# Pages of cached stick-breaking values: from the sync engine's queue to GpSimd's, in a hybrid decoder step

## The chip, the cores and the metric

The kernel runs on one core of a Trainium2 chip. The metric is the device time of one launch in microseconds (us). Three runs of the kernel before gave 1613.6, 1618.1 and 1619.06 us, median 1618.1.

## What is computed

One step of a one-layer decoder serves two groups at once: a prompt of 1024 tokens, and 8 samples of one token each, whose past (1024 positions) lies in a paged cache. Per layer there are six heads of forgetting attention (a softmax, "fox" below), six heads of stick-breaking attention ("sb"), a linear recurrence, an output projection, and a gated feed-forward part. What the change touches is the last line of the two attentions for the 8 samples: cached values, found through a page table, summed with weights that are ready by then.

```python
def gather_pages(pool, page_table):
    g = pool[page_table]                      # (8 samples, 8 pages) of 128 rows x 6 heads x 64
    return g.reshape(g.shape[0], g.shape[1] * g.shape[2], *g.shape[3:])

# forgetting attention
p = jax.nn.softmax(jnp.where(mask, s, -jnp.inf), axis=-1)
return jnp.einsum('bhqk,bkhd->bqhd', p.astype(v.dtype), v)
# stick-breaking attention
w = jnp.where(mask, jnp.exp(jax.nn.log_sigmoid(z) + tail), 0.0)
return jnp.einsum('bhqk,bkhd->bqhd', w.astype(v.dtype), v)
```

## The kernel before

The five engines have programs of their own, written out by hand, that meet at semaphores. SyncE (SP) issues most loads. The program has three stretches: input projections (to about 340 us), prompt attention with the sample attention woven into it (to about 590 us), and output projection and feed-forward (the rest).

In the attention stretch the order is fixed by a list of steps `g` (lines 364 to 450). TensorE does in each step, in this order: the transposes of an earlier unit's probabilities (`turn`, L1945), one sample job from the table `BEFORE`, the prompt scores (L1923 to L1932), in some steps the 24 matmuls of an input projection (L1867), the prompt values (L1963), and one sample job from the table `AFTER`. A step with the 24 matmuls is called a long step here, one without them a short step.

The values of the samples are 16 sets for fox and 16 for sb (`NSET`). Set n holds one page of each of four samples: four pages of 128 rows and 384 numbers, 192 KB each. Job `fv n` (BEFORE) multiplies the four fox pages with their weights, job `sv n` (AFTER) the four sb pages; both are `values_products` (L1967 to L1983, eight instructions at L1976). All jobs write one PSUM bank, `ps_dense`, so each waits (L1987) until VectorE has emptied it of the job before (`take_set`, L1044 and L1046). For fox, VectorE does this in `decode_step`, for sb in `take_after`, which stands between the scans of `break_stick` (L915) and the products that follow them (L920).

Each kind has one buffer of four pages: `k_page[:, 0]` for fox, `k_page[:, 1]` for sb. So set n+1 of a kind may be loaded only when TensorE has used set n. The loads come from SP (`v_pages`, L603 to L615): for each n it waits for job `fv n-1`, issues four fox loads, reads the four page numbers of the next set into registers (`pages_of`, L581), waits for job `sv n-1`, and issues four sb loads. The same registers serve both kinds. Semaphore `s_kl[kind]` counts the landings, and TensorE waits for it at L1974.

GpSimd (POOL) has little to do there. At the start it loads the 64 pages of log forget gates, 3 KB each, through its own queue (L723 to L727), then sets two tiles for the prompt (L730, L731), and next works on the output projection, at 770 us (L736).

Of the kernel before, what the change touches and what calls it, by code (L numbers as in the profile page):

```python
# [10 lines left out]
ds = bass.ds  # L11
# [3 lines left out]
def hybrid_step(nc, i, o):  # L15

    SEQ, D = i["x_prompt"].shape[1:]
    NB = i["x_sample"].shape[0]
# [7 lines left out]
    W = H * HD  # L26
# [5 lines left out]
    NPG = i["page_table"].shape[1]  # L32
    NPOOL = i["cache_fox_k"].shape[1]
# [11 lines left out]
    with ExitStack() as ctx:  # L45
# [3 lines left out]
        def sem(name):  # L49
            return ctx.enter_context(nc.semaphore(name))  # L50

        def sems(name, n):
            return [sem(f"{name}{k}") for k in range(n)]
# [33 lines left out]
        table = sbA("table", [1, NB * NPG], I32)  # L87
# [38 lines left out]
        k_page = sbA("k_page", [P, 2, NPG // 2, W + 1])  # L126
# [123 lines left out]
        s_pm = sem("s_pm")  # L250
# [3 lines left out]
        s_sq = sem("s_sq")  # L254
        s_kf = sems("s_kf", 2)
        s_kl = sems("s_kl", 2)
        s_ql = sem("s_ql")
        s_km = sem("s_km")
        t_m = sem("t_m")
# [173 lines left out]
        NSET = 2 * NPG  # L433
# [10 lines left out]
        JOB = {u: u for u in range(PRE)}  # L444
# [58 lines left out]
        def chunk_of(n):  # L503
            return KT // 2 * (n // KT) + n % (KT // 2), n // (KT // 2) % 2

        block = ctx.enter_context(nc.Block())

        ADA1 = 2 * KT * P // 512
# [16 lines left out]
        vpools = (i["cache_fox_v"][0].rearrange("n t h d -> n t (h d)"),  # L525
                  i["cache_sb_v"][0].rearrange("n t h d -> n t (h d)"))
# [3 lines left out]
        def _(sp):  # L530
# [21 lines left out]
            for h in range(2):  # L552
                t = slice(h * TT // 2, (h + 1) * TT // 2)
# [26 lines left out]
            def pages_of(first, step):  # L580
                return [sp.value_load(table[0:1, ds(first + x * step, 1)], min_val=0, max_val=NPOOL - 1) for x in range(4)]  # L581

            def page_load(pool, half, x, page):
                sp.dma_start(k_page[:, half, x, 0:W], pool[ds(page, 1)].rearrange("a t w -> (a t) w")).then_inc(s_kl[half], 16)  # L584
# [12 lines left out]
                        row = sq_scr[ds(b, 1), kind * W:kind * W + W].to_broadcast([P, W])  # L597
                        sp.dma_start(q_row[:], row).then_inc(s_ql, 16)

            def v_pages_of(n):  # L600
                return pages_of(n // NPG * 4 * NPG + n % NPG, NPG)

            def v_pages(n, pages):  # L603

                following = None
                for kind in range(2):
                    if n:
                        sp.wait_ge(s_pm, JOB[("fv%d", "sv%d")[kind] % (n - 1)] + 1)
                    else:
                        sp.wait_ge(s_kf[kind], 2 * NB + 1)  # L610
                    for x in range(4):
                        page_load(vpools[kind], kind, x, pages[x])
                    if kind == 0 and n + 1 < NSET:
                        following = v_pages_of(n + 1)
                return following  # L615

            for b in range(2):
                k_pages(b, 0)
# [10 lines left out]
            for kind in range(2):  # L629
                with sp.Fori(0 if kind else 2, NB) as b:  # L630
                    k_pages(b, kind)
            pages = v_pages_of(0)
            for n in range(NSET):
                pages = v_pages(n, pages)

# [12 lines left out]
            for t in range(NP2):  # L648
                n = SEQ if t < NP2 - 1 else SEQ // 2
# [52 lines left out]
        @block.gpsimd  # L702
        def _(pool):
            nc.gpsimd.memset(ident[:], 0.0).then_inc(s_idz, 1)
            pool.wait_ge(s_idz, 1)
            nc.gpsimd.affine_select(out=ident[:], in_=ident[:], compare_op=ALU.not_equal, fill=1.0, base=0,
                                    pattern=[[-1, P]], channel_multiplier=1).then_inc(s_ident, 1)

            nc.gpsimd.memset(mask_f[:], 0.0)
            nc.gpsimd.memset(ones_w[:], 1.0)  # L710
            nc.gpsimd.memset(tri[:], 1.0)
            nc.gpsimd.memset(ones[:], 1.0).then_inc(s_const, 1)
            pool.wait_ge(s_const, 1)
            nc.gpsimd.affine_select(out=mask_f[:, 0], in_=mask_f[:, 0], compare_op=ALU.is_ge, fill=-1e30, base=0,
                                    pattern=[[-1, P]], channel_multiplier=1)
            nc.gpsimd.affine_select(out=tri[:], in_=tri[:], compare_op=ALU.is_ge, fill=0.0, base=-1,
                                    pattern=[[-1, P]], channel_multiplier=1)
            nc.gpsimd.affine_select(out=mask_f[:, 1], in_=mask_f[:, 1], compare_op=ALU.is_ge, fill=-1e30, base=-1,
                                    pattern=[[-1, P]], channel_multiplier=1).then_inc(s_const, 1)

            pool.wait_ge(s_tab, 16)
            pool.wait_ge(s_vt, 3)
            with pool.Fori(0, NB) as b:  # L723
                for p in range(NPG):
                    page = pool.value_load(table[0:1, ds(b * NPG + p, 1)], min_val=0, max_val=NPOOL - 1)
                    pool.dma_start(lf_pages[:, p, ds(b, 1), :].rearrange("p a h -> p (a h)"),
                                   i["cache_fox_logf"][0][ds(page, 1)].rearrange("a t h -> (a t) h")).then_inc(s_lf, 16)  # L727

            pool.wait_ge(s_amm, ADA_N)
            nc.gpsimd.memset(f_rq[:].bitcast(F32), -1.0)  # L730
            nc.gpsimd.memset(f_rk[:].bitcast(F32), 1.0).then_inc(s_fz, 1)  # L731

            for n in range(3 * KT):
                a, b = SPANS[n // KT][0], min(SPANS[n // KT][1], SEQ)
                pool.wait_ge(n_hi, n + 1)
                nc.gpsimd.tensor_tensor(acts_lo[:, n % KT, a:b], h2_full[:, n % 2, 0:b - a], acts_hi[:, n % KT, a:b].bitcast(F32), ALU.subtract).then_inc(n_lo, 1)  # L736

            pool.wait_ge(y_b, 48)
            for n, tt in enumerate(ORDER):
                rows = P if tt < TT else NB  # L740
                pool.wait_ge(y_g, n + 1)
                nc.gpsimd.tensor_tensor(y_tile[n % 3][0:rows], y_tile[n % 3][0:rows], ln2b[0:rows], ALU.add).then_inc(y_o, 1)
# [1037 lines left out]
        def _(pe):  # L1780
# [186 lines left out]
            def values_products(kind, n):  # L1967

                bg, p = n // NPG, n % NPG
                cols = W + 1 - kind  # L1970
                if n == 0:
                    pe.wait_ge(d_a, (2, 5)[kind])
                own = kind == 0 and p == NPG - 1
                pe.wait_ge(s_kl[kind], 64 * (2 * NB + n + 1))  # L1974
                for x in range(4):
                    last = nc.tensor.matmul(ps_dense[32 * x:32 * x + H, 0:cols], scores[:, kind, p, 4 * bg + x], k_page[:, kind, x, 0:cols],  # L1976
                                            start=True, stop=not own)
                if own:
                    for x in range(4):
                        b = 4 * bg + x  # L1980
                        last = nc.tensor.matmul(ps_dense[32 * x:32 * x + H, 0:cols], d_self[:, b * H:b * H + H], smp_rows[0:NB, 0:cols],
                                                start=False, stop=True)
                return last  # L1983
# [46 lines left out]
            for u in range(PRE):  # L2030
# [7 lines left out]
                if u - 1 in ADA_AFTER:  # L2038
                    n = ADA1 + ADA_AFTER[u - 1]
# [239 lines left out]
```

## Time and profile before

| what | value |
|---|---|
| median of three runs | 1618.1 us |
| the profiled execution, its own time | 1616.15 us |
| its span, first to last instruction | 1614.5 us |
| mean granted TensorE clock | 0.958 of full |
| TensorE (PE) busy | 1490.1 us, 92% |
| VectorE (DVE) busy | 855.0 us, 53% |
| ScalarE (ACT) busy | 387.9 us, 24% |
| GpSimd (POOL) busy | 83.1 us, 5% |
| moved by DMA | 159.95 MB, mean 99 GB/s |

The busy shares say which engine works, not which one holds the end: that is read from the chain of waits and, stretch by stretch, from what TensorE sat idle for. Register work, waits and the issuing of DMAs are not counted as busy. SPq, ACTq and POOLq are the queues of instructions on which SyncE, ScalarE and GpSimd issue them. The time to landing runs from the issue to the last byte.

### The profile page before, as it was taken

Reading aid. Unit: us, or ns where it says so; the run is one execution under the profiler, and the core shown is the slowest. Engines: PE = TensorE matmul, PEld = TensorE weight load, DVE = VectorE, ACT = ScalarE, POOL = GpSimd, SP = SyncE. Lnnn points to the kernel's source line nnn. Section 1 sums busy time; section 2 is a strip of 40 time slices with the busy share of each in tenths; the row PEclk is TensorE's granted clock in tenths of the full one; section 3 lists DMA queues with packets and bytes.
Section 4 is the critical chain, followed back from the end, with each engine's and each line's share of the span. In section 5 each row is a group of like instructions: output and inputs, shape, how many; then the busy total and the mean of one; then the engine's idle time right before and its main releaser. Section 6 shows DMA issues by size and latency. Waiting matters only on the chain.

```text
span 1614.5 us, 25674 instructions
## 1 busy us (share of the span) xinstructions
PE 1490.1 (92%) x9800; PEld 1332.1 (83%) x9800; DVE 855.0 (53%) x1287; ACT 387.9 (24%) x631; POOL 83.1 (5%) x113
## 2 busy tenths in 40 slices
PE   6999998798877999779899999999999999999894
PEld 3878786675554778579889999999999999999894
DVE  3316887984454556572455444444544445444556
ACT  2212333343432455711352110000100000011022
POOL 0341000000000000000230000000000000000014
PEclk8999999799987999889999999999999999999997
DMA  9775753654764111431111111211012111211212
GB/s 342 246 248 145 211 160 108 191 153 138 221 190 148 46 34 41 156 109 51 39 47 58 39 39 42 64 43 48 29 49 66 39 42 33 69 40 46 61 40 92
DMA packets 178106, 159.95 MB, mean 99 GB/s; under 512 B 12267, under 2 KB 158327, under 8 KB 178018
## 3 DMA queue, kind: packets, MB, share of 16 engines
q1 hardware_dynamic: 145412, 141.15, 27.8%
q10 hardware_dynamic: 30566, 17.50, 3.8%
q8 instruction: 54, 0.88, 0.2%
q0 software_dynamic: 2048, 0.20, 0.2%
q14 instruction: 26, 0.21, 0.0%
HBM read 142.25 MB, written 13.79 MB: 97 GB/s over the span
## 4 chain that ended last, share of the span: by engine, by line
PE 77%; DVE 9%; issue 4%; ACT 3%; DMA 3%; SPq 3%; ACTq 0%; POOLq 0%; POOL 0%; DVEq 0%
PE ps L2089 42%; PE ps L1867 13%; PE ps L2097 8%; PE ps L1923 3%; PE ps L1963 2%; PE ps L1945 2%; PE ps L1976 1%; SPq L584 1%; DVE k_page L825 1%; PE ps L1790 1%; PE ps L2148 1%; SPq L581 1%; DVE ln_st L1190 1%; DMA k_page<-in_cache_fox_v 1%; PE ps L1932 1%
## 5 line engine op out<-in xcount | busy, mean ns | idle before, releaser
L2089 PE MATMUL ps<-acts_lo,w_hi 128*128 128x344 f32 x1008 | 213.9, 320 | 0.0
L2089 PE MATMUL ps<-acts_hi,w_hi 128*128 128x344 f32 x1008 | 213.8, 320 | 0.0
L2089 PE MATMUL ps<-acts_hi,w_lo 128*128 128x344 f32 x1008 | 212.8, 319 | 0.0
L1867 PE MATMUL ps<-acts_hi,w_hi 128*128 128x344 f32 (+1 forms) x552 | 188.2, 341 | 13.9 <-DVE scores L1002 5.9
L1867 PE MATMUL ps<-acts_lo,w_hi 128*128 128x344 f32 (+1 forms) x552 | 181.1, 328 | 0.0
L1867 PE MATMUL ps<-acts_hi,w_lo 128*128 128x344 f32 (+1 forms) x552 | 180.8, 328 | 0.0
L1131 DVE CAST w_hi<-w_raw 128x1024 fp32r<-128x1024 f32 x72 | 49.7, 691 | 235.7 <-PE ps L2089 226.8
L2089 PEld LDWEIGHTS ps<-acts_lo,w_hi 128*128 128x128 f32 x1008 | 170.6, 189 | 0.0
L2089 PEld LDWEIGHTS ps<-acts_hi,w_hi 128*128 128x128 f32 x1008 | 169.7, 188 | 0.0
L2089 PEld LDWEIGHTS ps<-acts_hi,w_lo 128*128 128x128 f32 x1008 | 167.9, 188 | 0.0
L1867 PEld LDWEIGHTS ps<-acts_hi,w_hi 128*128 128x128 f32 (+1 forms) x552 | 106.1, 192 | 33.8 <-issue 25.2
L1759 ACT ACTIVATE ffn_cols<-ps 128x10 f32 x22 | 4.0, 181 | 447.3 <-PE ps L2089 447.3
L1867 PEld LDWEIGHTS ps<-acts_lo,w_hi 128*128 128x128 f32 (+1 forms) x552 | 106.0, 192 | 1.5
L1867 PEld LDWEIGHTS ps<-acts_hi,w_lo 128*128 128x128 f32 (+1 forms) x552 | 105.6, 191 | 1.7
L915 DVE TENSOR_TENSOR_SCAN stick<-stick,ones 128x128 f32<-128x128 f32 (+7 forms) x48 | 62.6, 1345 | 73.4 <-ACT stick L1640 73.4
L1133 DVE TENSOR_TENSOR w_lo<-w_raw,w_hi 128x1024 fp32r<-128x1024 f32 x72 | 88.6, 1230 | 2.5
L2089 PE MATMUL ps<-g_lo,w_hi 128*128 128x344 f32 x408 | 86.5, 320 | 0.0
L2089 PE MATMUL ps<-g_hi,w_hi 128*128 128x344 f32 x408 | 86.4, 320 | 0.0
L2089 PE MATMUL ps<-g_hi,w_lo 128*128 128x344 f32 x408 | 86.2, 319 | 0.0
L1945 PEld LDWEIGHTS ps<-ident,pr 128*128 128x128 f32 x432 | 50.5, 148 | 35.7 <-issue 27.3
L1945 PE MATMUL ps<-ident,pr 128*128 128x128 f32 x432 | 66.2, 293 | 14.6 <-ACT w_raw L1615 8.3
L1615 ACT ACTIVATE w_raw<-ps 128x1024 f32<-128x1024 f32 (+2 forms) x72 | 58.3, 810 | 75.1 <-PE ps L1945 73.2
(327 smaller groups left out, 2399.6 us busy)
## 6 DMA issues: line engine op xcount, KB each, us to landing
w_ada<-in_w_ada SPq DMA_DIRECT2D x12, 2048.0 KB, 9.0
w_raw<-in_w_up SPq DMA_DIRECT2D x44, 512.0 KB, 3.8
k_page<-in_cache_fox_k SPq DMA_DIRECT2D x64, 192.0 KB, 2.9
k_page<-in_cache_sb_k SPq DMA_DIRECT2D x64, 192.0 KB, 2.9
k_page<-in_cache_fox_v SPq DMA_DIRECT2D x64, 192.0 KB, 3.4
k_page<-in_cache_sb_v SPq DMA_DIRECT2D x64, 192.0 KB, 2.9
w_raw<-in_w_in ACTq DMA_DIRECT2D x15, 512.0 KB, 5.0
w_raw<-in_w_down SPq DMA_DIRECT2D x16, 384.0 KB, 3.4
```

Source lines behind the costliest of these rows:

```text
L581: return [sp.value_load(table[0:1, ds(first + x * step, 1)], min_val=0, max_val=NPOOL - 1) for x in range(4)]
L584: sp.dma_start(k_page[:, half, x, 0:W], pool[ds(page, 1)].rearrange("a t w -> (a t) w")).then_inc(s_kl[half], 16)
L915: V.tensor_tensor_scan(left, left, ones[:].to_broadcast([P, nk]), 1.0, ALU.mult, ALU.mult).then_inc(b_s, 1)
L1131: V.tensor_copy(hi, w_raw[:, slot, 0:nk]).then_inc(g_wh, 1)
L1133: V.tensor_tensor(lo, w_raw[:, slot, 0:nk], hi.bitcast(F32), ALU.subtract).then_inc(g_ws, 1)
L1615: A.activation(pt[:, u % 2, :, 0:n], psT[:, :, 0:n], ACT.Copy).then_inc(t_e, 1)
L1867: last = nc.tensor.matmul(bank[0:cols, 0:CH], w[:, n % 2, k, 0:cols], a[:, k, c * CH:(c + 1) * CH], start=k == 0 and w is w_hi and a is ac ...
L1923: last = nc.tensor.matmul(bank[:, hd, 0:n], qT[r, t, rows], kT[r, t % 2, keys], start=True, stop=not fox and not diag)
L1945: last = nc.tensor.transpose(psT[:, hd, b * P:b * P + P], pr[:, halves(u)[hd], b * P:b * P + P], ident[:])
L1963: last = nc.tensor.matmul(ps_val[r, qb % 4 * P:qb % 4 * P + P], tok[:, t % 2, kb, r], pt[:, u % 2, hd, b * P:b * P + P], start=kb == 0, st ...
L2089: last = nc.tensor.matmul(proj_ps[half][:, c, 0:CH], w[:, half, k], a[:, k, c * CH:(c + 1) * CH], start=k == 0 and w is w_hi and a is hi, ...
L2097: last = nc.tensor.matmul(dst[:, 0:span[1] - span[0]], w, act[:, k, span[0]:span[1]], start=k == 0 and w is hi and act is a[0], stop=k == ...
```

## The change

SP now waits for and issues the fox values alone. GpSimd, behind its two memsets, goes through all 16 sets of sb values: it reads the four page numbers, waits for job `sv n-1`, and issues four loads on its own queue, which add to a new semaphore `s_vl`. TensorE waits for that one in the sb jobs. What is loaded, where to, and every matmul stay as they are.

```diff
+        s_vl = sem("s_vl")
...
+        def v_first(n):
+            return n // NPG * 4 * NPG + n % NPG
...
-            def v_pages_of(n):
-                return pages_of(n // NPG * 4 * NPG + n % NPG, NPG)
-
             def v_pages(n, pages):
 
-                following = None
-                for kind in range(2):
-                    if n:
-                        sp.wait_ge(s_pm, JOB[("fv%d", "sv%d")[kind] % (n - 1)] + 1)
-                    else:
-                        sp.wait_ge(s_kf[kind], 2 * NB + 1)
-                    for x in range(4):
-                        page_load(vpools[kind], kind, x, pages[x])
-                    if kind == 0 and n + 1 < NSET:
-                        following = v_pages_of(n + 1)
-                return following
+                if n:
+                    sp.wait_ge(s_pm, JOB["fv%d" % (n - 1)] + 1)
+                else:
+                    sp.wait_ge(s_kf[0], 2 * NB + 1)
+                for x in range(4):
+                    page_load(vpools[0], 0, x, pages[x])
+                if n + 1 < NSET:
+                    return pages_of(v_first(n + 1), NPG)
...
             nc.gpsimd.memset(f_rk[:].bitcast(F32), 1.0).then_inc(s_fz, 1)
+
+            for n in range(NSET):
+                pages = [pool.value_load(table[0:1, ds(v_first(n) + x * NPG, 1)], min_val=0, max_val=NPOOL - 1) for x in range(4)]
+                if n:
+                    pool.wait_ge(s_pm, JOB["sv%d" % (n - 1)] + 1)
+                else:
+                    pool.wait_ge(s_kf[1], 2 * NB + 1)
+                for x in range(4):
+                    pool.dma_start(k_page[:, 1, x, 0:W], vpools[1][ds(pages[x], 1)].rearrange("a t w -> (a t) w")).then_inc(s_vl, 16)
...
-                pe.wait_ge(s_kl[kind], 64 * (2 * NB + n + 1))
+                if kind:
+                    pe.wait_ge(s_vl, 64 * (n + 1))
+                else:
+                    pe.wait_ge(s_kl[0], 64 * (2 * NB + n + 1))
```

The order on SP before, at one turn of the value loads (TENSOR_LOAD reads a page number from the table, ISA is register work, `s_pm` counts TensorE's jobs):

```order
L584 DMA k_page<-in_cache_sb_v 128x384 [waits s_pm]
L584 DMA k_page<-in_cache_sb_v 128x384 x3
L584 ISA [waits s_pm]
L584 DMA k_page<-in_cache_fox_v 128x384
L584 ISA
L581 TENSOR_LOAD table
L581 ISA x2
```

In the change the sb rows are gone from SP; the fox loads are followed by the page numbers and then by the next fox wait.

The order on GpSimd in the change, at the head of the moved loads (L728 is L730 of before):

```order
L728 MEMSET f_rq 128x1024 [waits s_amm]
L729 MEMSET f_rk 128x1024
L732 TENSOR_LOAD table
L732 ISA x2
L738 ISA [waits s_kf1]
L738 DMA k_page<-in_cache_sb_v 128x384
L738 ISA
```

The four page numbers stand ahead of the wait, so behind it there are only four pairs of register work and issue. In the later sets the wait is for `s_pm`.

## Rows read from the trace of the kernel before

**Rows 1.** The chain that ended last, shares of the span by engine.
```profile
PE 77%; DVE 9%; issue 4%; ACT 3%; DMA 3%; SPq 3%; ACTq 0%; POOLq 0%; POOL 0%; DVEq 0%
```
**Rows 2.** TensorE's waits, 380 to 530 us: us in total, times, longest us.
```profile
PE ps L1976 <- DMA k_page<-in_cache_sb_v: 12.2, 6, 3.2
...
PE ps L1976 <- DMA k_page<-in_cache_fox_v: 1.1, 3, 0.5
```
**Rows 3.** SP's timeline: start us, us for all four issues, what.
```profile
388.48 1.76 SPq L584 DMA_DIRECT2D k_page<-in_cache_sb_v  x4
...
405.53 1.76 SPq L584 DMA_DIRECT2D k_page<-in_cache_sb_v  x4
...
422.25 1.76 SPq L584 DMA_DIRECT2D k_page<-in_cache_sb_v  x4
...
469.97 2.87 SPq L584 DMA_DIRECT2D k_page<-in_cache_sb_v  x4
473.03 1.89 SPq L584 DMA_DIRECT2D k_page<-in_cache_fox_v  x4
...
488.59 2.66 SPq L584 DMA_DIRECT2D k_page<-in_cache_sb_v  x4
```
**Rows 4.** TensorE's timeline, sb and fox jobs; in brackets the idle time before.
```profile
394.49 0.95 PE L1976 MATMUL ps<-k_page,scores 128*6 128x384 f32 x8 [2.32 <-DMA k_page<-in_cache_sb_v]
...
410.50 0.83 PE L1976 MATMUL ps<-k_page,scores 128*6 128x384 f32 x8 [0.79 <-DMA k_page<-in_cache_sb_v]
...
427.62 0.83 PE L1976 MATMUL ps<-k_page,scores 128*6 128x384 f32 x8 [1.83 <-DMA k_page<-in_cache_sb_v]
...
429.67 0.83 PE L1976 MATMUL ps<-k_page,scores 128*6 128x385 f32 x8 [0.20 <-DMA k_page<-in_cache_fox_v]
...
476.36 0.91 PE L1976 MATMUL ps<-k_page,scores 128*6 128x384 f32 x8 [2.64 <-DMA k_page<-in_cache_sb_v]
...
478.40 1.47 PE L1976 MATMUL ps<-k_page,scores 128*6 128x385 f32 x8 [0.51 <-DMA k_page<-in_cache_fox_v]
...
495.05 1.46 PE L1976 MATMUL ps<-k_page,scores 128*6 128x384 f32 x8 [3.15 <-DMA k_page<-in_cache_sb_v]
...
497.99 1.47 PE L1976 MATMUL ps<-k_page,scores 128*6 128x385 f32 x8 [0.42 <-DMA k_page<-in_cache_fox_v]
...
513.82 0.83 PE L1976 MATMUL ps<-k_page,scores 128*6 128x384 f32 x8 [1.51 <-DMA k_page<-in_cache_sb_v]
```
**Rows 5.** GpSimd's gate loads, L726: ns min/median/max, landing, and three of the timeline.
```profile
L726 POOLq MOVE d_acc<-in_cache_fox_logf x64: 29/29/38, 43.3 to 128.1; - x64
L726 POOL DMA_DIRECT2D d_acc<-in_cache_fox_logf x64: 537/537/929, 44.0 to 128.7; - x64
...
DMA to landing us min/median/max: 1.8/3.4/6.0
...
93.90 0.93 POOL L726 DMA_DIRECT2D d_acc<-in_cache_fox_logf  x1 [0.84 <-issue]
...
127.37 0.54 POOL L726 DMA_DIRECT2D d_acc<-in_cache_fox_logf  x1 [0.74 <-issue]
128.66 0.54 POOL L726 DMA_DIRECT2D d_acc<-in_cache_fox_logf  x1 [0.75 <-issue]
```
**Rows 6.** VectorE's timeline: two casts of weights, two emptyings after an sb job.
```profile
94.03 0.69 DVE L781 CAST w_hi<-w_raw 128x1024 fp32r<-128x1024 f32 x1
...
410.58 0.69 DVE L781 CAST w_hi<-w_raw 128x1024 fp32r<-128x1024 f32 x1
...
412.45 0.55 DVE L1046 TENSOR_TENSOR d_acc<-d_acc,ps 128x384 f32<-128x384 f32 x1
...
518.12 0.53 DVE L1046 TENSOR_TENSOR d_acc<-d_acc,ps 128x384 f32<-128x384 f32 x1
```
**Rows 7.** Two windows: us, PE, PEld, DVE, ACT, POOL busy, PEclk, DMA share, GB/s.
```profile
422.00:430.00 8.00, 5.97 (x59) 3.35 (x58) 4.19 (x9) 2.60 (x4) 0.00 (x0) 1.00 0.70 220
476.00:480.00 4.00, 3.13 (x20) 0.79 (x22) 3.76 (x5) 0.39 (x1) 0.00 (x0) 0.62 0.74 242
```

More of the change, by code:

```diff
@@ L631, in _ @@
                     k_pages(b, kind)
-            pages = v_pages_of(0)
+            pages = pages_of(v_first(0), NPG)
             for n in range(NSET):
```

## The prediction

> **What bounds the kernel now.** I read the chain of waits first: 77% of it is TensorE [rows 1], and GpSimd has no share. A change to loads can only matter where TensorE stands still for them. TensorE's waits between 380 and 530 us show that: 12.2 us in 6 waits for sb pages, 1.1 us in 3 waits for fox pages [rows 2]. The two timelines then say where. All six waits lie in short steps, since a long step has the 24 matmuls of a projection between two sb jobs. One short step looks like this: job sv ends, SP starts the next four sb issues at 405.53 us and has them out in 1.76 us [rows 3], and TensorE starts the next sv at 410.50 after 0.79 us idle [rows 4]. So a set is ready 4.97 us after its first issue. For the first five waits, in order of time, this is 6.0, 5.0, 5.4, 6.4 and 6.5 us [rows 3, 4]. Four issues of 1.76 us and 0.33 us each put 0.48 us between starts, the last at 1.43 us; its landing takes the other 3.5 to 4 us. What decides is therefore the time from the end of one sv to its next four pages, not the order of waits on SP.
>
> **The change, part by part.** *Taken from SP:* the sb wait and 64 issues. The fox issues stood behind the sb issues. Where SP was quick this cost them almost nothing, since the sb issues are over before the next fv ends. Twice it was slow: 2.87 and 2.66 us for four [rows 3], so fox pages left about 1.1 and 0.9 us later than they could. The fox waits behind them are 0.51 and 0.42 us [rows 4], but they follow an sb job that waited itself; fox earlier gives nothing while sb is late. I count 0, and at most those 0.9 us together.
>
> *Added on GpSimd:* per set four page reads, ahead of the wait and so hidden in the steps, and four issues behind it. No large load stands on this queue before, so the price comes from the gate loads, which also write 128 partitions. From MOVE (128.1 in the first row) to the start of the recorded issue (128.66) there are about 0.6 us, then 0.54 us of generation [rows 5]. SP's issue needs no such start. The first sb load thus leaves 0.6 us later. Between two issues the bounds are 0.54 us (the recorded part alone) and 1.29 us (127.37 to 128.66, with a page read between, [rows 5]). If the 0.6 us of the sequencer runs beside the generation of the load before, 0.65 us are left; without overlap 1.1 us. I take 0.75, nearer the first, since a page read fell away. Three spacings of 0.75 instead of 0.48 make 0.8. With 0.6 that is **1.4 us later** for every sb set. Bounds: 0.6 (the data, not the issues, set the pace) and 3.0 us (0.6 plus three times 0.81). The landing I take as SP's; the gate loads land in 3.4 us in the median but in 1.8 at best [rows 5], which is the room for a gain.
>
> *What of 1.4 us reaches the end.* In long steps nothing. In the six short ones:
> - 394.49: all of it, 1.4.
> - 410.50: ends at 411.33, but VectorE empties it only at 412.45 [rows 6], slack 1.1: 0.3 is left.
> - 427.62: the fv behind it waited 0.20 for fox anyway [rows 4]: 1.2.
> - 476.36: now ends at 478.7; with an emptying of 0.55 the next fv starts at 479.2 instead of 478.40: 0.8.
> - 495.05: likewise 498.5 or 498.6 instead of 497.99: 0.6.
> - 513.82: ends at 514.65, emptied at 518.12 behind scans [rows 6], slack 3.4: 0.
>
> Sum 4.3 us. **The clock** adds to it: around the wait of 2.64 us the granted clock is 0.62 over 4 us, around that of 1.83 us it stays 1.00 [rows 7]; 0.62 is a mix of 1.2 and 2.4 GHz. The wait at 427.62 would grow to 3.2 us. I add one such fall, 4 x 0.38 = 1.5 us; bounds 0 and two (the wait at 410.50 grows to 2.2). Total **+5.8 us**.
>
> *A rule against the change.* The gate load at 93.90 took 0.93 instead of 0.54 us, and a cast on VectorE ran from 94.03 to 94.72 [rows 5, 6]: the generation ended 0.11 us behind the cast. In the value stretch the cast at 410.58 begins some 5 us after the trigger, when that set's issues (2.9 + 0.5 us) are out, so I price this at 0; four issues each met by a cast would cost 4 x 0.39 = 1.6 us more. The Trainium skill, "SBUF — State Buffer", section "SBUF: two separate sides", says that GpSimd cannot write descriptors while VectorE runs a copy in a mode that takes both ports. By that rule, the trace agrees. By it the sum would change only if the issues met such an operation, and there would be 1.6 us on such a set.
>
> **The rivals.** *A, no change that can be measured.* The issues are hidden by the data: in a short step the DMA engines are 70% busy at 220 GB/s [rows 7], and four pages of 0.79 MB take 3.6 us at that rate, most of what follows the first issue. Then only the first 0.6 us counts: 0.6 at 394.49, 0.4 at 427.62, 0 elsewhere, no new fall of the clock: +1.0 us. For it speaks that DMA share; against it, that the last of SP's issues already lands 3.5 us after its start, as long as an unhurried load.
>
> *B, much slower: two queues share the same engines.* On SP's queue the sb pages go first, the fox pages follow 1.9 us later. From two queues they would be served in turn: at 1.9 us some 0.42 MB of sb are moved and 1.7 us are left, which at half rate become 3.4. So sb is 1.4 + 1.7 = 3.1 us later, and 3.1 + 2.0 + 2.9 + 2.5 + 2.3 + 0 = 12.8 us reach the end, with two falls of the clock +15.8. It decides once fox issues go out before the sb set is down, which is so in each short step. For it speaks the 70% share; against, that fox issues reach the engines late too. The Trainium skill, "DMA: Bandwidth & Descriptors", section "Issuing engines are not separate DMA queues", says that loads from any engine run on the same 16 DMA engines and interleave, and that a second issuer saves only issue time. No row here shows GpSimd's queue beside a full one.
>
> *C, faster: GpSimd's loads are down sooner.* With issues 0.54 apart and the best landing of its rows, 1.8 us, plus 0.8 for the 192 KB (at 242 GB/s, [rows 7]) a set is ready 0.6 + 1.6 + 2.6 = 4.8 us after the trigger. Against 6.0, 5.0, 5.4, 6.4 and 6.5 us that gives 1.2 + 0.2 + 0 (fox binds at 429.67) + 1.1 + 1.2 = 3.7 us, where fox, freed of SP's slow issues, comes 1.1 and 0.9 us earlier too, and two falls of the clock less, 3.0: -6.7 us. The point at which it turns is 5 us from trigger to ready. The 12.2 us of sb waits are what it lives on; against it stands the median landing of 3.4 us for only 3 KB.
>
> **How the numbers follow.** The profiled execution took 1616.15 us, 1.95 under the median of 1618.1; its sum is 1616.15 + 5.8 = 1622.0, and for the median of the runs I add the same 5.8: 1623.9. A measurement of this kernel tells about 0.3%, 4.85 us, from no change. Chances: the forecast 0.34, A 0.32, B 0.15, C 0.19. The forecast's own range, from one-third of the slacks used up to 3.0 us per set and two falls of the clock, is 1621 to 1632; it ends mostly above 1623. Faster by over 0.3% holds most of C: 0.17. Within 0.3% are A, the rest of C and a part of the forecast: 0.39. Slower 0.44. The range 1612 to 1632 leaves out the lower half of C and most of B.
>
> **What would show it.** In the trace of the changed kernel the last of four GpSimd issues should begin about 2.9 us after the end of the sv before, and the sb waits of TensorE should grow from 12.2 to about 19 us in 6 or 7 waits, the fox waits stay near 1. The windows around 429 and 432 us should show a clock under 1.00. Spacings above 1 us, or landings beyond 4 us, mean a worse result; sb waits under 12.2 us mean C. If the sb waits grow as said and the time does not, the slack on VectorE was larger than I took it.

## The result: 6.1 us slower, and where in the trace they lie

The changed kernel took 1624.58 us in the median of its 20 runs (1617.82 to 1631.01), the kernel before 1618.7 us in 20 runs beside them (1608.49 to 1628.0). The ratio is 1.0038, 95% interval 1.0025 to 1.0052: some 6.1 us slower, 4.0 to 8.4. The profiled execution took 1623.83 us with a span of 1622.2, which is 7.68 us over the profiled execution of before; the mean granted clock is 0.958 in both.

The page of the changed kernel: engine shares of the chain that ended last, which answers to [rows 1].
```profile
PE 78%; DVE 8%; issue 4%; DMA 3%; ACT 3%; SPq 1%; ACTq 0%; POOLq 0%; POOL 0%; DVEq 0%
```
SP's queue fell from 3% to 1% of the chain and GpSimd's stands at 0%. Read alone, that line would make the change a small success. It is not one, since the share of TensorE went up by what the waits inside TensorE's part cost.

TensorE's waits between 379 and 545 us (us in total, times, longest), to be held against [rows 2]:
```profile
PE ps L1986 <- DMA k_page<-in_cache_sb_v: 26.1, 7, 5.9
PE ps L1986 <- DVE d_acc L1051: 2.8, 1, 2.8
PE ps L2027 <- DVE d_acc L1053: 1.4, 1, 1.4
PE ps L1986 <- DVE d_acc L1053: 0.3, 1, 0.3
```
And the other waits of the kernel before, from the same view over 379 to 530 us:
```profile
PE ps L1976 <- DVE d_acc L1046: 4.5, 3, 3.3
PE ps L1976 <- DVE d_acc L1044: 2.8, 1, 2.8
PE ps L2017 <- DVE d_acc L1046: 2.4, 1, 2.4
...
PE ps L1976 <- ACT kT L1493: 1.0, 1, 1.0
```
The sb waits more than doubled, by 13.9 us. But the waits for VectorE fell from 9.7 to 4.5 us, the 1.1 us of fox waits are gone, and 1.0 us for ScalarE too: 7.3 us of other waits were taken over by the sb wait that now comes ahead of them. What is left, 6.6 us, is about the size of the slowdown. To see it as time, take the same piece of work in both kernels, from the start of the first sb job to the start of the last. First before, then the change (window, us, TensorE busy, granted clock, DMA share, GB/s):
```profile
387.59:526.48 138.89, 114.48 (x835) 68.34 (x833) 64.86 (x98) 45.26 (x66) 0.00 (x0) 0.88 0.60 187
```
```profile
389.13:533.72 144.59, 115.06 (x834) 66.83 (x832) 64.90 (x98) 45.30 (x66) 32.54 (x60) 0.87 0.57 180
```
The stretch is 5.7 us longer: TensorE's time outside matmuls went from 24.4 to 29.5 us (+5.1) and its busy time rose by 0.6 us at a clock of 0.87 instead of 0.88. The first job starts 1.54 us later than before; that is no part of the change, since in the repeat below it starts at 385.07 us, earlier than either. Of the 7.68 us between the two profiled executions 0.4 us are left for all the rest of the program.

GpSimd's timeline (start, us for the issues, how many, idle before); five of its groups:
```profile
390.64 2.31 POOL L738 DMA_DIRECT2D k_page<-in_cache_sb_v  x4 [27.95 <-PE ps L1986]
...
410.86 2.31 POOL L738 DMA_DIRECT2D k_page<-in_cache_sb_v  x4 [7.93 <-PE ps L1986]
...
499.23 0.54 POOL L738 DMA_DIRECT2D k_page<-in_cache_sb_v  x1 [7.16 <-PE ps L1986]
501.43 1.73 POOL L738 DMA_DIRECT2D k_page<-in_cache_sb_v  x3 [1.66 <-issue]
...
519.75 2.65 POOL L738 DMA_DIRECT2D k_page<-in_cache_sb_v  x4 [7.44 <-PE ps L1986]
```
TensorE's timeline of the changed kernel, sb jobs (two whose end is the trigger, then four that wait):
```profile
389.13 0.83 PE L1986 MATMUL ps<-k_page,scores 128*6 128x384 f32 x8
...
398.49 1.47 PE L1986 MATMUL ps<-k_page,scores 128*6 128x384 f32 x8 [4.78 <-DMA k_page<-in_cache_sb_v]
...
409.35 0.83 PE L1986 MATMUL ps<-k_page,scores 128*6 128x384 f32 x8
...
417.74 1.46 PE L1986 MATMUL ps<-k_page,scores 128*6 128x384 f32 x8 [3.33 <-DMA k_page<-in_cache_sb_v]
...
507.86 1.46 PE L1986 MATMUL ps<-k_page,scores 128*6 128x384 f32 x8 [5.95 <-DMA k_page<-in_cache_sb_v]
...
526.31 1.46 PE L1986 MATMUL ps<-k_page,scores 128*6 128x384 f32 x8 [3.44 <-DMA k_page<-in_cache_sb_v]
```
**How to read the two together.** The sb job at 389.13 ends at 389.96. GpSimd's first recorded issue begins at 390.64, 0.68 us later; SP's began 0.06 us after it (387.59 + 0.83 = 388.42, and 388.48 in [rows 3]). Four issues last 2.31 us with 0.54 us each, so starts are (2.31 - 0.54) / 3 = 0.59 us apart (SP: 0.48), and the last begins 2.45 us after the job. SP's fox loads now begin at 391.96, 0.45 us before GpSimd's last sb load of this set; in the kernel before they began after it (390.43 against 389.91). Then the next sb job starts at 398.49, 8.5 us after the end of the one before. Over the six short steps this time was 6.1, 5.0, 5.4, 6.5, 6.5 and 5.3 us before, and is 8.5, 7.6, 6.9, 7.2, 9.3 and 7.2 us now: 2.0 us more in the mean. Only 0.62 + 3 x 0.11 = 0.95 us of that is the issuing, and 1.66 us in one set is a gap on GpSimd between its first and second load at 499.23. Spread over the six, the gap is 0.28 us. The rest, about 0.75 us per set, is landing.

The two issuing lines by duration (ns min/median/max), in the changed kernel:
```profile
L588 SPq DMA_DIRECT2D k_page<-in_cache_fox_v x64: 332/333/342, 354.9 to 522.6; - x64
...
L738 POOL DMA_DIRECT2D k_page<-in_cache_sb_v x64: 536/536/876, 360.4 to 530.2; - x64
```
And SP's line in the kernel before:
```profile
L584 SPq DMA_DIRECT2D k_page<-in_cache_fox_v x64: 332/333/2080, 353.3 to 512.1; - x64
...
L584 SPq DMA_DIRECT2D k_page<-in_cache_sb_v x64: 332/381/1490, 359.3 to 516.1; - x64
```
In this trace SP's slow issues are gone. The prediction counted such a gain at 0, and it stays at 0: no wait for fox pages was of any size before. It is not certain either that the change removed them, since in fox_late and delay below, where SP also issues fox pages alone, the longest take 1778 and 1387 ns.

### The profile page after: what moved, and what is told of

The parts are those of the page before. It is cut to its first block, busy times and chain, and to the rows that moved or that the text cites. A ratio compares the mean times of both kernels' runs of the same rounds, so it can differ in the third digit from the quotient of the medians.

```text
span 1622.2 us, 25930 instructions
## 1 busy us (share of the span) xinstructions
PE 1493.7 (92%) x9800; PEld 1331.4 (82%) x9800; DVE 855.8 (53%) x1287; ACT 387.4 (24%) x631; POOL 117.7 (7%) x177
## 4 chain that ended last, share of the span: by engine, by line
PE 78%; DVE 8%; issue 4%; DMA 3%; ACT 3%; SPq 1%; ACTq 0%; POOLq 0%; POOL 0%; DVEq 0%
PE ps L2099 41%; PE ps L1874 14%; PE ps L2107 8%; PE ps L1930 3%; PE ps L1952 2%; DMA k_page<-in_cache_sb_v 2%; PE ps L1970 2%; PE ps L1986 2%; PE ps L1797 1%; DVE k_page L832 1%; PE ps L2158 1%; DVE scores L834 1%; DVE ln_st L1197 1%; PE ps L1910 1%; PE ps L1803 1%
## 5 line engine op out<-in xcount | busy, mean ns | idle before, releaser
L1952 PE MATMUL ps<-ident,pr 128*128 128x128 f32 x432 | 69.6, 303 | 13.0 <-ACT w_raw L1622 8.3
```

The lines of the kernel that those rows point to most:

```text
L1952: last = nc.tensor.transpose(psT[:, hd, b * P:b * P + P], pr[:, halves(u)[hd], b * P:b * P + P], ident[:])
```

## The experiments

Every ratio is against runs of the kernel before on the same chip; it compares runs made side by side and can differ a little from the quotient of two medians. "Ready" is, in each trace, the time from the first recorded sb issue to the start of the sb job that waits for it.

### Is it GpSimd, or the second queue? Both kernels without the fox pages

The fox sets 1 to 15 are not loaded in either of these two, so that sb has the DMA engines almost to itself. (The jobs still run, on the pages of set 0.)

sp_alone, in the kernel before:
```diff
                 for kind in range(2):
+                    if n and kind == 0:
+                        if n + 1 < NSET:
+                            following = v_pages_of(n + 1)
+                        continue
...
-                pe.wait_ge(s_kl[kind], 64 * (2 * NB + n + 1))
+                pe.wait_ge(s_kl[kind], 64 * (2 * NB + (n if kind else 0) + 1))
```


> The kernel before, with the fox sets 1 to 15 not loaded (their jobs multiply the pages of set 0; the work on TensorE is the same). SP's queue then carries the sb loads alone in the value stretch. If sb pages go first on one queue anyway, an sb set is ready 4.9 to 5.3 us after its first issue as before, the fox waits (1.1 us) go, and the time is 0 to 3 us under before. If the fox pages of the set before had been in the way of sb, sb is ready in about 4.3 us and the time is 4 to 8 us under before.

pool_alone, in the changed kernel:
```diff
                 if n:
-                    sp.wait_ge(s_pm, JOB["fv%d" % (n - 1)] + 1)
+                    return
...
-                    pe.wait_ge(s_kl[0], 64 * (2 * NB + n + 1))
+                    pe.wait_ge(s_kl[0], 64 * (2 * NB + 1))
```


> The changed kernel, with the fox sets 1 to 15 not loaded. GpSimd's queue is then the only full one. Theory 'shared engines' (the landing of the last sb page grew by about 1 us because fox pages are served in between from the other queue): an sb set is ready about 5.9 us after the end of the sv before (0.65 start, 1.77 for three spacings, 3.5 landing), against 6.7 to 9.2 in the changed kernel; time 1 to 3 us over before. Theory 'slow path' (a load issued by GpSimd lands later even alone): ready in 6.9 us or more, time 4 to 6 us over before.

sp_alone took 1611.32 us, ratio 0.9972 [0.9956, 0.9989], 4.5 us under the kernel before where I had expected at most 3; pool_alone 1617.93 us, 0.9998 [0.9975, 1.002]. TensorE's waits for sb pages, and the first job that waits, in sp_alone:
```profile
PE ps L1980 <- DMA k_page<-in_cache_sb_v: 9.2, 6, 2.7
```
```profile
399.24 1.47 PE L1980 MATMUL ps<-k_page,scores 128*6 128x384 f32 x8 [1.51 <-DMA k_page<-in_cache_sb_v]
```
The same in pool_alone, with GpSimd's issues between them:
```profile
PE ps L1983 <- DMA k_page<-in_cache_sb_v: 15.7, 7, 4.6
```
```profile
389.39 2.31 POOL L735 DMA_DIRECT2D k_page<-in_cache_sb_v  x4 [27.88 <-PE ps L1983]
```
```profile
394.69 0.91 PE L1983 MATMUL ps<-k_page,scores 128*6 128x384 f32 x8 [2.23 <-DMA k_page<-in_cache_sb_v]
```
On a free path GpSimd's sets are ready 5.30, 5.25, 4.89, 5.01, 5.22 and 5.16 us after their first issue (7.34 in the set with the gap); SP's, in sp_alone, are ready 5.05 us after it (394.19 to 399.24), then 4.89, 4.98, 5.27, 5.86 and 4.45 us. So there is nothing slow in a load that GpSimd issued. In the changed kernel, with fox pages under way, the same figure is 7.85, 6.88, 6.21, 6.02, 6.49, 8.63 (gap) and 6.56 us, 1.5 us more in the mean of those without the gap. Two things follow. First, what is left of the change without fox pages, the later issues, costs 0.26% by the two ratios, about 4 us; their intervals overlap a little, so this is a size and no proof. From the start of the first sb job to that of the last the two profiled executions differ by 6.1 us (first sp_alone, then pool_alone):
```profile
393.15:527.32 134.17, 111.27 (x835) 66.68 (x833) 64.66 (x98) 45.17 (x66) 0.00 (x0) 0.90 0.37 111
```
```profile
387.88:528.18 140.30, 115.16 (x835) 69.31 (x833) 64.86 (x98) 45.52 (x66) 32.53 (x60) 0.88 0.34 106
```
The last issue of a set is only 0.7 us later here, since SP itself is slower in sp_alone than before: it begins 0.21 us after the job and spaces its issues by 0.52 us. The second thing: the late landings come only when fox pages are there.

### Fox pages sent after the sb pages: fox_late

The changed kernel, with SP holding each fox set until the sb set before it is down.
```diff
                     sp.wait_ge(s_pm, JOB["fv%d" % (n - 1)] + 1)
+                    sp.wait_ge(s_vl, 64 * n)
```


> The changed kernel, but SP waits with a fox set until the sb set of the job before has landed. Nothing then moves beside an sb set but ScalarE's transfers. 'Shared engines': sb sets are ready 5.2 us after the first GpSimd issue, as where no fox pages were loaded (6.0 to 8.6 in the change), the sb waits fall from 26 to about 16 us. The fox sets leave 4 us later in short steps and are waited for: 15 us or more of fox waits, time 8 to 16 us over before. If the sb landings stay above 6 us, it was not the fox pages that slowed them.

1641.7 us, ratio 1.0156 [1.012, 1.0191]. GpSimd's first issues, TensorE's next two jobs, and its waits over the value stretch (379 to 560 us; the profiled execution took 1653.2 us, so these sums are rather high):
```profile
394.49 2.31 POOL L739 DMA_DIRECT2D k_page<-in_cache_sb_v  x4 [29.35 <-PE ps L1987]
```
```profile
400.04 1.47 PE L1987 MATMUL ps<-k_page,scores 128*6 128x384 f32 x8 [2.50 <-DMA k_page<-in_cache_sb_v]
406.93 1.47 PE L1987 MATMUL ps<-k_page,scores 128*6 128x385 f32 x8 [4.38 <-DMA k_page<-in_cache_fox_v]
```
```profile
PE ps L1987 <- DMA k_page<-in_cache_fox_v: 24.4, 6, 5.8
PE ps L1987 <- DMA k_page<-in_cache_sb_v: 15.5, 7, 4.7
```
The sb sets are ready after 5.55, 4.98, 5.15, 4.67, 4.95, 7.40 (gap) and 5.24 us, as in pool_alone, though all fox pages are loaded. With the same issuing engine, the same queue and the same amount of data, only the fox pages' place in time is another. This shows that it was the fox pages of the other queue, sent at the same time, that slowed the sb landings. The Trainium skill, "DMA: Bandwidth & Descriptors", section "Queues, rings and completion order", says that a DMA engine takes turns between the queues that have work for it. By that rule, these landings agree. As a remedy it is worse than the illness, since the fox jobs then wait 24.4 us; I had expected 8 to 16 us of loss and it was 25.

### Lateness alone, on one queue: sp_late

The kernel before, with two page reads between SP's sb wait and its sb issues. Nothing goes to GpSimd.
```diff
                         sp.wait_ge(s_kf[kind], 2 * NB + 1)
+                    if kind:
+                        for x in range(2):
+                            sp.value_load(table[0:1, ds(n, 1)], min_val=0, max_val=NPOOL - 1)
                     for x in range(4):
```


> The kernel before, all loads on SP, with two more page reads (0.43 us each) between the sb wait and the first sb issue. sb pages leave 0.9 us later, close to the 1.0 us by which GpSimd is later, and stay ahead of the fox pages on one queue; fox issues move 0.9 us too. 'Late issue suffices': sb sets are ready 0.9 us later, the sb waits grow by 4 to 6 us (to about 17), the time by 4 to 7 us, as much as the change. If the change owes half or more to the second queue: the time grows by 2 to 4 us, the sb waits stay well under the 26 us of the change.

1622.65 us, ratio 1.0044 [1.0024, 1.0065]: +7.1 us, as much as the change within the intervals. SP's sb issues behind the first job, that job and the next, TensorE's waits, and the whole stretch:
```profile
386.07 1.76 SPq L584 DMA_DIRECT2D k_page<-in_cache_sb_v  x4
```
```profile
384.02 0.83 PE L1979 MATMUL ps<-k_page,scores 128*6 128x384 f32 x8
...
392.04 0.98 PE L1979 MATMUL ps<-k_page,scores 128*6 128x384 f32 x8 [3.44 <-DMA k_page<-in_cache_sb_v]
```
```profile
PE ps L1979 <- DMA k_page<-in_cache_sb_v: 19.3, 7, 3.9
```
```profile
384.02:529.36 145.34, 118.31 (x834) 69.91 (x832) 65.14 (x98) 45.41 (x66) 0.00 (x0) 0.85 0.57 179
```
The first issue is 1.2 us behind the end of the job instead of 0.06, so it is 1.16 us later and not 0.9 as I had expected, and the fox issues behind it are later too. The sb waits rise to 19.3 us, which is what I had forecast for the change. The stretch is 6.5 us longer than before, of which 2.6 us are time outside matmuls and 3.8 us slower matmuls: the granted clock is 0.85 over the stretch, a mix of 1.2 and 2.4 GHz, against 0.88. So a late issue by itself, on SP and on one queue, is enough for a slowdown of this size. It doesn't prove that the change's 6 us are made of the same parts: there the clock gave 0.6 us and the waits 5.1.

### Both kinds on GpSimd's queue: both_pool

GpSimd issues fox and sb in the order that SP had; SP issues no value page. The second queue goes. I had meant the issue price of the change to stay, and in part it does not, as the trace shows.
```diff
-            for n in range(NSET):
-                pages = v_pages(n, pages)
...
+            for n in range(NSET):
+                for kind in range(2):
+                    if n:
+                        pool.wait_ge(s_pm, JOB[("fv%d", "sv%d")[kind] % (n - 1)] + 1)
...
+                    for x in range(4):
+                        pool.dma_start(k_page[:, kind, x, 0:W], ...).then_inc(s_vl[kind], 16)
```


> Both kinds of value pages on GpSimd's queue, in SP's old order. Nothing is interleaved from a second queue, every issue is GpSimd's. 'Shared engines': the last sb page lands again 3.5 to 3.9 us after its issue, an sb set is ready about 6 us after the sv before; the fox set behind it is late by issue alone; time 3 to 5 us over before, less than the change. 'Slow path': landings stay 4.5 us or more, sb ready after 7 us, time 8 us or more over before.

1620.56 us, ratio 1.0037 [1.0018, 1.0056]. TensorE's waits, the first sb job and the next, which waits, and GpSimd's issues:
```profile
PE ps L1987 <- DMA k_page<-in_cache_sb_v: 12.6, 7, 2.7
PE ps L1987 <- DMA k_page<-in_cache_fox_v: 5.6, 4, 1.6
```
```profile
386.24 0.83 PE L1987 MATMUL ps<-k_page,scores 128*6 128x384 f32 x8
...
393.03 0.83 PE L1987 MATMUL ps<-k_page,scores 128*6 128x384 f32 x8 [2.21 <-DMA k_page<-in_cache_sb_v]
```
```profile
387.40 2.12 POOL L739 DMA_DIRECT2D k_page<-in_cache_sb_v  x4 [4.59 <-PE ps L1987]
...
426.99 0.54 POOL L739 DMA_DIRECT2D k_page<-in_cache_fox_v  x1
429.19 1.73 POOL L739 DMA_DIRECT2D k_page<-in_cache_fox_v  x3 [1.66 <-issue]
```
Ready falls back to 5.63, 5.40, 5.04, 5.12, 5.39, 5.70 and 5.31 us: in one queue the sb pages have the engines first again. The sb waits halve against the change, and the median time is the same as the change's within the intervals. That does not tell what the longer landings cost, because three other things differ. The fox pages now wait for GpSimd too, and their waits rise from 1.1 to 5.6 us. The profiled execution was the fastest of its runs (1614.73 us, 5.8 under their median), so its waits are rather low. And the sb issues are cheaper than in the change: the first begins 0.33 us after the job (387.07 to 387.40) and not 0.68, and the four are 0.53 us apart and not 0.59, so the last begins after 1.9 us instead of 2.45.

The trace has one difference that goes with the earlier start. In the change the register move (MOVE) that belongs to the first load comes behind the wait (390.1 us, for the issue at 390.64), in both_pool it is done ahead of it (384.4 us, for the issue at 387.40). SP's traces have the same pair: move ahead of the wait in the kernel before (385.9, start 0.06 us after the job), behind it in sp_alone and mirror (start 0.21 us after). So some 0.35 of the 0.62 us of GpSimd's later start may belong to the order of its instructions and not to GpSimd. No run changes that order alone, so this is not shown.

### The kinds exchanged: mirror

Fox on GpSimd, sb on SP; otherwise the changed kernel.
```diff
+                    pool.wait_ge(s_pm, JOB["fv%d" % (n - 1)] + 1)
...
+                for x in range(4):
+                    pool.dma_start(k_page[:, 0, x, 0:W], vpools[0][ds(pages[x], 1)].rearrange("a t w -> (a t) w")).then_inc(s_vl, 16)
```


> The change with the kinds swapped: fox values on GpSimd's queue, sb values stay on SP. Theory 'late issue' (only the 1.0 us of later issue counts, for the kind that TensorE needs first): sb ready as before, fox 1 us later, which short steps mostly hide; time 0 to 2 us over before. Theory 'shared engines': the sb pages are slowed although SP issues them, ready 1 us later than before; time 3 to 6 us over before. Theory 'slow path': fox pages become the ones waited for, sb waits stay at 12 us, fox waits grow from 1 to 8 us or more.

1621.11 us, ratio 1.0025 [1.001, 1.004]. In TensorE's waits the loss has moved to the kind whose pages are late:
```profile
PE ps L1986 <- DMA k_page<-in_cache_sb_v: 12.8, 7, 4.6
PE ps L1986 <- DMA k_page<-in_cache_fox_v: 10.2, 4, 4.7
```
Slower than before again, though sb, with the larger waits, stayed on SP. (SP's first sb issue begins 0.21 us after the job here.) Either kind is late when it goes to GpSimd, and the two intervals don't tell the two apart. The waits are those that I had expected for the "slow path", which pool_alone excludes, and the sb sets were not slowed as expected for "shared engines": five of SP's sets were ready 4.6 to 5.0 us after their first issue. This agrees with the order of the issues, which that expectation left out: GpSimd's fox loads begin only at 390.61 us, when all four sb loads of the set are out (the last at 389.9). Two sb sets took 6.3 and 7.8 us, behind slow issues of 2.46 and 3.10 us for four.

### One more microsecond: delay

The changed kernel, with two page reads between GpSimd's wait and its issues.
```diff
                     pool.wait_ge(s_kf[1], 2 * NB + 1)
+                for x in range(2):
+                    pool.value_load(table[0:1, ds(v_first(n), 1)], min_val=0, max_val=NPOOL - 1)
                 for x in range(4):
```


> The changed kernel with two more page reads on GpSimd between the wait and the first issue. A page read took 0.5 us in the gate loads, so every sb set is issued 1.0 us later. Theory 'late issue counts one for one': seven short steps, of which five or six have no slack left, so the sb waits grow from 26 to 31 or 32 us and the time is 4 to 6 us over the change (10 to 12 over before). If the fox pages on the other queue set the pace and sb merely slips behind them, the sb set is ready 1.0 us or less later and the time grows by 0 to 3 us over the change.

1639.98 us, ratio 1.0145 [1.0122, 1.0168]: +23.4 us. The issues begin 1.76 us after the end of the job, 1.1 us later than in the change. Waits and stretch:
```profile
PE ps L1988 <- DMA k_page<-in_cache_sb_v: 35.3, 7, 6.2
```
```profile
386.47:547.07 160.60, 121.21 (x834) 69.30 (x832) 65.32 (x98) 45.44 (x66) 32.81 (x60) 0.81 0.50 162
```
The direction is as expected, the size about three times as large. The sb waits grew by 9.2 us, in the stretch TensorE's time outside matmuls by 9.9, and the busy time by 6.2 us for the same matmuls, at a clock of 0.81. No slack is left in front of the waits by then, so each microsecond reaches the end in nearly every short step, and the longer pauses cost clock on top. The first microsecond (the change) cost 6 us, the second 16 by these two stretches and 17 by the two ratios.

### Half of a set on GpSimd: split_sb and split_fox

In the kernel before, pages 2 and 3 of each sb set (split_sb) or of each fox set (split_fox) go to GpSimd, the other two stay on SP.
```diff
-                    for x in range(4):
+                    for x in range(2 if kind == 1 else 4):
...
+                for x in range(2, 4):
+                    pool.dma_start(k_page[:, 1, x, 0:W], vpools[1][ds(pages[x - 2], 1)].rearrange("a t w -> (a t) w")).then_inc(s_vl, 16)
```


> The kernel before, with two of the four sb pages of each set issued by GpSimd, the other two and all fox pages by SP. The last issue starts about 1.24 us after the trigger (0.65 + 0.59) instead of 1.43. 'Shared engines': the two GpSimd pages now share the engines with fox pages that SP issues 1 us sooner than before, so a set is ready 5.2 to 6.2 us after the trigger; time 0 to 4 us over before. If only issue time counted, a set would be ready 0.2 us earlier and the time 0 to 2 us under before.

> The kernel before, with two of the four fox pages of each set issued by GpSimd. sb pages all go out on SP within 1.43 us as before and are in front of half the fox pages. sb ready 5.0 to 5.4 us after the trigger; fox ready within 0.3 us of before. Time within 3 us of before. If GpSimd's two fox pages overtake sb, the sb waits grow above 15 us and the time by 3 us or more.

split_sb: 1619.38 us, ratio 1.0008 [0.9993, 1.0022], sb waits 10.3 us in 7, fox waits 3.4. split_fox: 1621.69 us, 1.0032 [1.0015, 1.005], sb waits 9.9 us, fox waits 5.9. Two issues on each of two engines make up for GpSimd's start, and split_sb is the one form with a second queue that is not measurably slower; it isn't faster either. split_fox is not explained: its profiled stretch, 136.9 us, is shorter than before's, and its runs are slower, 5.2 us by the ratio, where I had expected at most 3. The profiled execution was the fastest of its runs (1617.68 us), which may be a part of it. The rest stays open.

### Each page reloaded after its own matmul: early_sp

In the kernel before, SP waits for one matmul at a time instead of the whole job.
```diff
+                        if n and x < 3:
+                            sp.wait_ge(s_vf[kind], 3 * (n - 1) + x + 1)
+                        if n and x == 3:
+                            sp.wait_ge(s_pm, JOB[("fv%d", "sv%d")[kind] % (n - 1)] + 1)
                         page_load(vpools[kind], kind, x, pages[x])
```


> The kernel before, all on SP, but each page is loaded again as soon as its own matmul is through, not when the whole job of four is. A job of four takes 0.83 us, so the first issue of a set starts about 0.6 us earlier, the last at most 0.2 us earlier if SP's 0.48 us between issues binds from the first one on (0.6 us earlier then). If the time from the end of one sv to its pages is what decides, a set is ready 0.5 us earlier, the sb waits fall from 12 to 9 us and the time by 2 to 4 us; one clock fall less would add 1.5. If issue time hides behind data anyway, nothing changes within 1 us.

1618.17 us, ratio 1.0003 [0.9985, 1.0021]. It was meant as a version better than both. In the trace SP's first issue stands at 389.13 us, where the job that began at 388.29 is over: 0.84 us behind the start of the job, against 0.89 in the kernel before, where I had expected some 0.6 us earlier. With sb waits of 10.4 us and fox waits of 3.9 nothing was won. So the edit hardly made the issues earlier, and why the end of the first matmul did not release SP sooner no run here tells. An sb job lasts only 0.83 us, so there was little to win.

### The gap on GpSimd's queue: shift, and the change once more: after_again

shift loads set 0 twice in the changed kernel, so that all later loads stand four places further on the queue (TensorE counts one set more).
```diff
                     pool.wait_ge(s_kf[1], 2 * NB + 1)
+                    for x in range(4):
+                        pool.dma_start(k_page[:, 1, x, 0:W], ...).then_inc(s_vl, 16)
+                    pool.wait_ge(s_vl, 64)
```


> The changed kernel, with set 0 of the sb pages loaded twice, one load after the other has landed (there is time: 27 us until TensorE needs it). In all kernels with this queue so far, the 114th load on GpSimd's queue came 1.66 us late, after the 113th; in the change that is the second page of set 12, in a short step, which was ready after 8.6 us instead of about 6.5. If the gap goes by the count of loads on the queue, it now stands in set 11, whose pages are needed only in a long step: set 12 is ready in 6.5 us, its sb wait falls from 5.9 to about 4 us, and the value stretch is about 1.5 to 2 us shorter than in the change. If the gap goes by the place in the program or by what else moves at that time, it stays in set 12.

> The changed kernel once more, beside shift on the same chip: 0.25 to 0.5% over before, the gap behind the first page of set 12, sb waits of about 26 us.

shift: 1623.08 us, ratio 1.0039 [1.0019, 1.0059]. after_again: 1624.63 us, 1.0048 [1.0027, 1.0068], with sb waits of 25.8 us in 7 and a stretch of 144.94 us, so the picture of the first profile repeats. GpSimd's issues in shift:
```profile
485.70 0.54 POOL L741 DMA_DIRECT2D k_page<-in_cache_sb_v  x1 [5.95 <-PE ps L1989]
487.91 1.73 POOL L741 DMA_DIRECT2D k_page<-in_cache_sb_v  x3 [1.67 <-issue]
495.99 2.31 POOL L741 DMA_DIRECT2D k_page<-in_cache_sb_v  x4 [6.36 <-PE ps L1989]
```
The gap moved one set ahead, as it should if it goes by the count of loads on the queue: it stands behind the 113th load on GpSimd's queue (the 64 gate loads counted) in each of the eight traces that have so many, behind the first page of set 12 in the change and of set 11 here. In both_pool that is a fox page at 426.99, and there is another gap 64 loads later (504.11 to 507.42). split_sb and split_fox have 96 loads on that queue and no gap. Set 12, which lost it, was still ready only 7.6 us after its first issue, where I had expected 6.5. Its wait fell from 5.95 to 4.89 us, the stretch stayed at 144.6 us, and no time was won. So the gap is real, and as a part of the 6 us it is not measurable.

## Why the prediction was right, and which of its terms were not

The sign, the place and the size held: 1623.9 us forecast, 1624.58 measured; +5.8 us forecast, +6.1 [4.0, 8.4] measured. The loss is in the short steps, in the time from the end of an sb job to its next four pages, and a late issue alone brings one as large (sp_late). The terms are another matter, and the good total owes something to two errors that cancel.

- **Start, 0.6 us:** right (0.62 more than SP's), though both_pool, with 0.33 us after the job, suggests that it need not be so much.
- **Spacing, 0.75 us: too long.** It is 0.59: with about 0.5 us from the register move to the recorded start (390.1 to 390.64) and 0.54 us of issue, most of the preparation must lie beside the load before. With it the issuing costs 0.95 us per set and not 1.4, and the last issue begins 2.45 us after the job, not 2.9.
- **"The landing I take as SP's": this step failed.** It holds without fox pages (pool_alone) and with fox pages held back (fox_late), but in the changed kernel a set lands about 0.75 us later on average than with SP, and the gap adds its 1.66 us once. The 0.75 is even small: two of SP's own sets, ready after 6.4 and 6.5 us, had been held up by slow issues of 2.87 and 2.66 us for four [rows 3], where GpSimd's take 2.31. Rival B had the mechanism, "two queues share the same engines", at too high a price: it put sets 3.1 us later and the time +15.8; they are 2.0 us later. Together the terms gave 2.0 us where I had 1.4, and sb waits of 26.1 us instead of "about 19".
- **What reaches the end, 4.3 us: slack undercounted.** The slack list took one step after another on the times of before. In the run 13.9 us of added sb wait took over 7.3 us of waits for VectorE, fox pages and ScalarE, and the time outside matmuls grew by 5.1 us. The slack behind the sb waits swallowed what the landings added.
- **Clock, 1.5 us: too much.** TensorE's busy time in the stretch rose by 0.6. The fall forecast at the wait of 427.62 did come (1.00 between 422 and 430 us before, 0.64 between 432 and 440 in the change, around the same job), but the stretch as a whole kept 0.87 against 0.88. And the worry was sound: in sp_late it rose by 3.8 and in delay by 6.7 us over before. Which pauses cost clock I could not have told from the rows of before, and from these few profiles I still can't.
- **Fox gain, 0:** right. In the profile of the change no fox issue was slow (342 ns at most, 2080 before), and nobody was waiting for them.
- **Casts on VectorE, 0:** right. Of 64 loads only one met a cast: the longest took 876 instead of 536 ns, in the group at 519.75.
- **Rivals:** A (+1.0) fell, as the issues are not hidden: lateness alone cost 7.1 us in sp_late. C (-6.7) needed a set ready under 5 us from the trigger; the fastest in the change took 6.7.

**What stays open:** how the 6.1 us divide between issue and landing. pool_alone against sp_alone gives about 4 us by the ratios (6.1 by the stretches) for the issue alone, 0.7 us later; sp_late 7.1, for 0.2 us more lateness than in the change. both_pool, 6.0 without the slower landings, does not isolate them, since its fox waits are larger and its sb issues cheaper. The intervals are too wide for a division. The gap's share, and split_fox, are open too.

## What to carry to other kernels

When a buffer is reloaded as soon as it is read and the next use is near, the price of a load is the time from the releasing instruction to the last byte. Moving it to another engine changes three things in that: the start of the issue (0.68 against 0.06 us here, and 0.33 in both_pool), the spacing (0.59 against 0.48) and the place that the load had ahead of others in a common queue. Write down all three before moving a load, look at which instructions stand between the wait and the first issue, and if the old queue sent the urgent pages first, count that as something you give up.

A wait that grows by 14 us need not cost 14: look for the waits behind it which it takes over. The same slack is used up only once, and the second microsecond of delay cost more than twice the first.

## What the runs showed of the hardware that I had not expected

- **A gap on GpSimd's queue by count.** Between its 113th and 114th load GpSimd stood 1.66 us without a recorded cause, wherever in the program that load was; in both_pool again 64 loads later, with 2.77 us idle before the next. What it is no run here tells. That is one set in sixteen here. A kernel that issues many urgent loads from GpSimd may meet it more often; no run here goes beyond 192 loads.
- **SP's issues are slow at times, and not only when SP issues both kinds.** Their median is 333 to 382 ns. The longest fox issue took 2080 ns with both kinds on SP. With fox alone it took 342, 357 and 684 ns (the change, shift, after_again), but 1387 and 1778 in delay and fox_late, and with sb alone 1429 and 1201 in sp_alone and mirror. What makes them slow no run here tells.
- **Lateness and clock together.** The same matmuls (834 records) took 115.06 us in the change and 121.21 us in delay, at granted clocks of 0.87 and 0.81.
